# Adding the gathered rows of tiles 5 to 8 on TensorE instead of VectorE, with a ring of 16 rows

## The chip, the cores and the metric

One core of a Trainium2 chip runs the whole program. The metric is the device time of one execution in microseconds (us). The engines are TensorE (PE, matmuls into the PSUM accumulators), VectorE (DVE, elementwise work and reductions), ScalarE (ACT, activations), GpSimd (POOL, here mainly the issuer of the gathers) and SyncE (SP, which issues loads). Each has its own instruction stream; they meet at semaphores. 16 DMA engines carry out all transfers.

## The reference, cut to what matters

The program is one transformer layer: a prompt of 1,024 tokens and 64 sample tokens go through three attention-like branches, a merge and a layer norm, which gives `x1`, and then through the PEER layer. The change touches only the PEER layer:

```python
def block(xb):                                   # 128 tokens
    s = ...                                      # scores of 8 heads x 2 x 128 keys
    s1, i1 = lax.top_k(s[:, :, 0], 16); s2, i2 = lax.top_k(s[:, :, 1], 16)
    top, sel = lax.top_k(all 256 sums, 16)       # -> idx, 8 x 16 experts a token
    g = jax.nn.softmax(top, axis=-1)
    hid = jnp.einsum('thkd,td->thk', u_tab[idx], xb)
    act = g * jax.nn.gelu(hid)
    return jnp.einsum('thk,thkd->td', act, v_tab[idx])
x = layer_norm(ALPHA * x1 + block(x1))
```

Each token picks 128 of 16,384 experts, each with a row of `u_tab` and one of `v_tab` of 1,024 float32 numbers. Everything is in float32.

## The kernel before

Tokens go in nine tiles of 128 (one on each SBUF partition); tile 8 holds the 64 sample tokens twice, so that each half does half of their experts, and needs only 64 rows of work. The front of the network (projections, attention, merge, scores) runs in three groups of 2, 3 and 4 tiles, mostly on TensorE; class `Peer` does the PEER work of tiles whose scores are ready beside the next group's front. `Peer.rest` is what is left when the last front is over: the end of tile 4, which lies in the method's first call, and tiles 5 to 8.

A "row" here is one expert slot of a tile: a gather (`fetch`, L1566) brings for each of the 128 tokens the 8 KB that hold its expert's `u` and `v` side by side, 1 MB in all, into a buffer `row[b]` of 128 x 2048. Four rows make a unit (`ROWS` = 4), 32 units a tile (`UNITS`), 16 in tile 8. There are 8 row buffers. For each row VectorE does:

- the dot (L1754): the `u` half times `x1`, summed along the row into one column of `hid`;
- one unit later the add (L1770): `y += coef * v half`, which also frees the buffer.

In between ScalarE takes the gelu of a unit's four sums (L1654) and VectorE multiplies by the softmax shares (`weigh`, L1760). The order on VectorE is written out in `vector_step`: weigh the unit before, then four times dot of this unit, add of the unit before, with instructions of the next tile's top-k (`next_rounds`) put between them over units 1 to 30 (`EARLY_PARTS`). After unit 0 comes the layer norm of the tile before (`norm`, eight instructions or so), for which ScalarE gives the root. ScalarE also sets `y = ALPHA * x1` for the next tile (L1643), stores the result and, at the end of a tile, loads the next `x1` over the old one (L1637), behind the last dots.

GpSimd issues the gathers in a loop. Before each it waits on the semaphore `added`: row r may be fetched when row r-8 is added. Per unit it copies four indices to a staging buffer (L1577). At a tile's start it takes over the indices (L1590), once the top-k is through, and loads the next scores (L1559). Before tile 8, VectorE first moves the second half of the indices into place (L1871), behind the last dot and add of tile 7, and GpSimd waits for this.

Of the kernel before, what the change touches and what calls it, by code (L numbers as in the profile page):

```python
# [24 lines left out]
P = 128  # L25
# [1448 lines left out]
class Peer:  # L1474
# [15 lines left out]
    def __init__(self, sem, dr, ph, n_tiles, late):  # L1490
        self.dr, self.n_tiles, self.late = dr, n_tiles, late
# [59 lines left out]
    def gather(self, block):  # L1551
# [31 lines left out]
        def tile(pool, n, late=False):  # L1583
            following = not isinstance(n, int) or n < last
            blocks, half = self.units_of(n) // self.BLOCK, LATE // self.BLOCK
            pool.wait_ge(self.picked, self.KSTEP * n + self.KSTEP)
            apart(pool, dr["unwaited"])
            if not following:
                pool.wait_ge(self.halved, 1)
# [3 lines left out]
            if following and not late:  # L1593
                load_score(pool, n + 1)
            start = 0
            if late:
                with pool.Fori(start, half) as i:
                    units(pool, n, i)
                load_score(pool, n + 1)
                start = half  # L1600
            with pool.Fori(start, blocks) as i:  # L1601
                units(pool, n, i)

        @block.gpsimd
        def _(pool):
# [5 lines left out]
            for stop in sorted({0, last, *self.late}):  # L1611
# [6 lines left out]
                n = stop + 1  # L1618

# [13 lines left out]
    def load_x1(self, act, n):  # L1633

        src = self.dr["x1"][n] if isinstance(n, int) else self.dr["x1"][bass.ds(n, 1)].rearrange("a p n -> p (a n)")
        act.wait_ge(self.dotted, ROWS * UNITS * n + 2 * ROWS)
        act.dma_start(self.x1[:], src).then_inc(self.x1_loaded, 16)  # L1637

    def set_y(self, act, n):
        act.wait_ge(self.x1_loaded, 16 * n + 16)  # L1640
        self.dve.wait(act, n - 1, "norm")
        if self.units_of(n) == UNITS:
            act.activation(self.y[:], self.x1[:], ACT.Copy, scale=ALPHA).then_inc(self.y_set, 1)  # L1643
        else:

            for (r, _), scale in zip(self.HALVES, (ALPHA, 0.0)):
                act.activation(self.y[r], self.x1[r], ACT.Copy, scale=scale).then_inc(self.y_set, 1)
# [29 lines left out]
    def scalar_close(self, act):  # L1677

        last = self.n_tiles - 1
        act.wait_ge(self.added, ROWS * UNITS * last + ROWS * (self.units_of(last) + 3))  # L1680
        act.dma_start(self.out[0:NEW, :], self.y[NEW:P, :]).then_inc(self.brought, 16)
        self.finish_tile(act, self.n_tiles - 1)
        self.store_tile(act, self.n_tiles - 1, None)
# [160 lines left out]
    def rest(self, block):  # L1844

        per_tile = UNITS * ROWS
        last = self.n_tiles - 1

        @block.scalar
        def _(act):  # L1850
            n0 = -(-self.a_at // per_tile)
            assert max(self.late) < n0 < last
            self.scalar(act, per_tile, n0 * per_tile)
            with act.Fori(n0, last) as n:
                for j in range(UNITS):
                    self.scalar_unit(act, n, j, True, EARLY_PARTS)
            for j in range(self.units_of(last)):
                self.scalar_unit(act, last, j, True, None)
# [3 lines left out]
        def _(v):  # L1862
            n0 = -(-self.v_at // per_tile)
            self.vector(v, per_tile, n0 * per_tile)
            with v.Fori(n0, last) as n:
                for j in range(UNITS):
                    for k in range(ROWS):
                        self.vector_step(v, n, j, k, True, EARLY_PARTS)
            rows, second = self.HALVES[1]
            v.wait_ge(self.picked, self.KSTEP * self.n_tiles)  # L1870
            v.tensor_copy(self.index_next[rows, 0:self.TKN // 2], self.index_next[rows, second]).then_inc(self.halved, 1)  # L1871
            for j in range(self.units_of(last)):
                for k in range(ROWS):
                    self.vector_step(v, last, j, k, True, None)
            self.vector_close(v)

# [11 lines left out]
def build(nc, dr):  # L1888

    with nc.semaphore("unwaited") as unwaited:  # L1890
# [39 lines left out]
        with ph.ctx, ExitStack() as own:  # L1930
            starts = [sum(x["tiles"] for x in GROUPS[:g]) for g in range(len(GROUPS) + 1)]
            with nc.Block() as block:
# [20 lines left out]
                peer.rest(block)  # L1953
# [103 lines left out]
```

## Time and profile before

| | us |
|---|---|
| median of 3 runs | 5219.49 (5214.43 to 5241.15) |
| the profiled execution | 5217.44 |
| its span | 5215.6 |
| VectorE busy | 3676.9 (70%) |
| TensorE busy | 2732.2 (52%) |
| GpSimd busy | 1502.4 (29%) |
| ScalarE busy | 1161.1 (22%) |
| gathers (queue q0): share of the 16 DMA engines | 58.3%, 1151.42 MB |

Shares over the whole span mix stages: TensorE's work is all in the first three quarters. A time in the trace is counted from the span's start. Tile 5's first dot starts at 3850.04 us and the last row's at 5194.85, so the stretch that the change rewrites is a quarter of the span. A window of the trace gives busy time per engine (number of instructions in brackets), the TensorE clock that was granted (1.0 is 2.4 GHz, 0.5 is 1.2 GHz), the share of time that the DMA engines were busy, and their rate.

### The profile page before, as it was taken

How to read it: one execution, taken by the hardware profiler on the slowest of the kernel's cores; microseconds unless marked ns; L12 is line 12 of the kernel's file. 1: busy time of each engine (PE TensorE's matmuls, PEld its weight loads, DVE VectorE, ACT ScalarE, POOL GpSimd, SP SyncE). 2: the span in 40 equal slices, each digit the busy share in tenths (PEclk: the TensorE clock that was granted, in tenths of full speed). 3: DMA queues.
4: the chain of work that ended last, by engine and by line, in shares of the span. 5: the costliest groups of instructions: out<-in, count | busy, mean ns of one | idle time of the engine just before them, and what ended most of it. 6: DMA issues, size and time to landing. Idle time of an engine off the chain costs nothing. (4 is left out here: it accounts for less than half of the span.)

```text
span 5215.6 us, 35243 instructions
## 1 busy us (share of the span) xinstructions
PE 2732.2 (52%) x8368; PEld 1495.1 (29%) x8368; DVE 3676.9 (70%) x6451; ACT 1161.1 (22%) x1815; POOL 1502.4 (29%) x1385
## 2 busy tenths in 40 slices
PE   8678884457866983456898978977300000000000
PEld 6466642344533332343232323433200000000000
DVE  0111367895766888896454546877799989989988
ACT  0330101582211102695343431211000000000000
POOL 0000033232322343111111112323244444445544
PEclk9789996568978995677898988988655555555555
DMA  5234499778888998657889878989689899899898
GB/s 203 94 133 161 153 379 338 249 254 330 347 345 330 364 389 307 218 195 285 334 320 352 312 279 327 372 337 382 249 305 363 330 355 353 339 358 364 337 353 321
DMA packets 311553, 1579.54 MB, mean 303 GB/s; under 512 B 36407, under 2 KB 95851, under 8 KB 155630
## 3 DMA queue, kind: packets, MB, share of 16 engines
q0 software_dynamic: 158288, 1151.42, 58.3%
q1 hardware_dynamic: 122558, 377.48, 19.2%
q10 hardware_dynamic: 30560, 49.03, 2.5%
q8 instruction: 50, 0.82, 0.1%
q14 instruction: 97, 0.79, 0.0%
HBM read 1526.55 MB, written 50.99 MB: 302 GB/s over the span
## 5 line engine op out<-in xcount | busy, mean ns | idle before, releaser
L1566 POOL DMA_INDIRECT peer_row<-in_peer_uv,peer_staged x1088 | 1344.5, 1236 | 2966.8 <-DVE peer_y L1770 2777.1
L1754 DVE SCALAR_TENSOR_TENSOR peer_row<-peer_row,peer_x 128x1024 f32<-128x1024 f32 x1088 | 1326.5, 1219 | 279.7 <-DMA peer_row<-in_peer_uv,peer_staged 225.4
L1770 DVE SCALAR_TENSOR_TENSOR peer_y<-peer_row,peer_coef,peer_y 128x1024 f32<-128x1024 f32 x1088 | 1391.4, 1279 | 0.2
L1654 ACT ACTIVATE peer_coef<-peer_hid 128x4 f32<-128x4 f32 x272 | 55.8, 205 | 2303.5 <-DVE peer_row L1754 2302.1
L243 PE MATMUL pr_b<-pr_xT,pr_w 128*128 128x256 f32 (+2 forms) x1152 | 390.7, 503 | 106.5 <-DMA pr_xT<-in_xT 76.7
L814 PE MATMUL gs_gp<-gs_xT,gs_w 128*128 128x256 f32 (+2 forms) x1152 | 392.9, 495 | 52.1 <-DMA gs_w<-in_w_gate 47.9
L243 PEld LDWEIGHTS pr_b<-pr_xT,pr_w 128*128 128x128 f32 x1152 | 226.0, 197 | 269.8 <-issue 178.8
L814 PEld LDWEIGHTS gs_gp<-gs_xT,gs_w 128*128 128x128 f32 x1152 | 223.1, 194 | 210.4 <-issue 144.2
L1213 PE MATMUL sa_z<-sa_kc,sa_qpad 128*64 128x512 f32 x512 | 258.4, 664 | 32.5 <-DMA sa_kc<-in_cache_k 32.5
L824 PE MATMUL gs_bp<-gs_brT,gs_w 128*128 128x256 f32 (+2 forms) x768 | 265.7, 495 | 18.2 <-DMA gs_brT<-scratch_mT 13.3
L1003 PE MATMUL rt_b<-mg_zT,rt_w 128*128 128x256 f32 (+2 forms) x768 | 256.2, 498 | 31.9 <-DMA rt_w<-in_w_q 31.9
L1202 PE MATMUL sa_o<-sa_vc,sa_aT 128*64 128x512 f32 x512 | 230.0, 603 | 15.1 <-ACT sa_aT L1311 15.1
L594 PE MATMUL at_aTp<-at_ident,at_soft 128*128 128x128 f32 x288 | 73.5, 382 | 229.6 <-ACT at_soft L669 229.6
L243 PE MATMUL pr_b<-pr_w,pr_xT 128*128 128x512 f32 x432 | 188.7, 598 | 8.9 <-ACT pr_st L284 8.9
L1003 PEld LDWEIGHTS rt_b<-mg_zT,rt_w 128*128 128x128 f32 x768 | 149.6, 195 | 137.9 <-issue 65.1
L1559 POOL DMA_DIRECT2D peer_score<-scratch_scores x9 | 5.0, 555 | 632.5 <-SPq L1948 627.3
L824 PEld LDWEIGHTS gs_bp<-gs_brT,gs_w 128*128 128x128 f32 x768 | 147.3, 193 | 125.7 <-issue 79.1
L922 PE MATMUL mx_mp<-mx_w,mg_zT 128*128 128x512 f32 x288 | 135.0, 630 | 56.0 <-DMA mx_w<-in_w_out 51.6
L434 DVE BATCH_NORM_STATS2 lb_stats<-lb_gv 128x6 f32<-128x512 f32 x9 | 6.2, 689 | 198.7 <-DMA lb_uT<-scratch_uT 198.7
L1577 POOL COPY peer_staged<-peer_index 128x4 uint32 x272 | 145.2, 534 | 2.9 <-POOL peer_index L1590 1.0
L1213 PEld LDWEIGHTS sa_z<-sa_kc,sa_qpad 128*64 128x64 f32 x512 | 75.5, 152 | 206.6 <-issue 205.8
L1654 ACT ACT_TABLE_LOAD x102 | 130.9, 1283 | 15.6 <-DVE peer_out L730 6.9
(199 smaller groups left out, 3682.8 us busy)
## 6 DMA issues: line engine op xcount, KB each, us to landing
sa_kc<-in_cache_k SPq DMA_DIRECT2D x128, 512.0 KB, 8.4
sa_vc<-in_cache_v SPq DMA_DIRECT2D x128, 512.0 KB, 7.4
pr_w<-in_w_in SPq DMA_DIRECT2D x27, 2048.0 KB, 11.0
gs_w<-in_w_gate SPq DMA_DIRECT2D x36, 1024.0 KB, 9.6
rt_w<-in_w_q SPq DMA_DIRECT2D x24, 1024.0 KB, 8.5
peer_row<-in_peer_uv,peer_staged POOLq DMA_INDIRECT x1088, 7.7
gs_w<-in_w_br SPq DMA_DIRECT2D x24, 512.0 KB, 5.3
gs_w<-in_w_br SPq DMA_DIRECT2D x12, 1024.0 KB, 7.8
```

Source lines behind the costliest of these rows:

```text
L243: last = pe.matmul(out, lhsT(k), rhs(k), start=k == 0, stop=k == KD - 1)
L814: last = pe.matmul(gate_ps[j % 2][:, 0:n], wbuf[ug % 3][:, k, mf * P:(mf + 1) * P], xT[:, k, c0:c0 + n], start=k == 0, stop=k == KD - 1)
L824: last = pe.matmul(branch_ps[j % 2][:, 0:n], wbuf[ub % 3][:, k, mf * P:(mf + 1) * P], brT[:, KOFF[b] + k, c0:c0 + n], start=k == 0, stop=k ...
L922: last = pe.matmul(mix_ps[j % 4][:], zT[:, k, n * P:(n + 1) * P], w[:, c, k, :], start=k == 0, stop=k == KD - 1)
L1003: last = pe.matmul(bank[j % 4][:, 0:n], wbuf[u % 3][:, k, b * P:(b + 1) * P], xT[:, k, c0:c0 + n], start=k == 0, stop=k == KD - 1)
L1202: last = pe.matmul(o_ps[:, hf * 512:(hf + 1) * 512], aT[s][:, k * R:(k + 1) * R], vc[s][:, k, hf * 512:(hf + 1) * 512], start=False, stop= ...
L1213: last = pe.matmul(z[s][:], qpad[:, h * R:(h + 1) * R], kc[s][:, :, h * P:(h + 1) * P], start=h == 0, stop=h == HEADS - 1)
L1566: pool.indirect_dma_start(out=self.row[b][:], out_offset=None, in_=dr["peer_uv"], in_offset=bass.IndirectOffsetOnAxis(ap=self.staged[slot] ...
L1577: pool.tensor_copy(self.staged[s][:], self.index[:, bass.ds((i * self.BLOCK + s) * ROWS, ROWS)])\
L1654: act.activation(self.coef[:, c], self.hid[:, c], ACT.Gelu_apprx_tanh).then_inc(self.gelued, 1)
L1754: v.scalar_tensor_tensor(out=self.row[b][:, 0:D], in0=self.row[b][:, 0:D], scalar=1.0, in1=self.x1[:], op0=ALU.mult, op1=ALU.mult, accum_o ...
L1770: v.scalar_tensor_tensor(out=self.y[:], in0=self.row[b][:, D:2 * D], scalar=self.coef[:, col:col + 1], in1=self.y[:], op0=ALU.mult, op1=AL ...
```

## The change

In tiles 5 to 8 the add leaves VectorE. ScalarE makes from each weight column a diagonal matrix of 128x128 (identity times a scale per partition), and TensorE multiplies it with the row's `v` half in two matmuls of 512 columns that sum a whole tile in two PSUM banks (two pairs, used in turn). TensorE now signals `added`. `norm` first adds the two banks to `y`. It now comes after unit 1 of the next tile, and `weigh` after the first dot of the next unit. Eight more row buffers make a ring of 16 (the space is free once the fronts are over), so row r waits for row r-16. `x1` has a second buffer, loaded in unit 3 for the next tile. Indices are staged 32 at a time. The three full tiles are written out one after another on ScalarE and VectorE, where there was a loop.

The functions inside `rest` are, in this order, GpSimd's, TensorE's, ScalarE's (`diagonals` and the unit) and VectorE's (`step`).

```diff
     def norm(self, v, n):
         v.wait_ge(self.added, ROWS * UNITS * n + ROWS * (self.units_of(n) + 3))
+        if n >= self.tail:
+            v.wait_ge(self.y_set, n + 1 if self.units_of(n) == UNITS else n + 2)
+            for hf, part in enumerate(self.y_ps[(n - self.tail) % 2]):
+                c = slice(hf * 512, (hf + 1) * 512)
+                v.tensor_tensor(self.y[:, c], self.y[:, c], part[:], op=ALU.add).then_inc(self.topped, 1)
+            v.wait_ge(self.topped, 2 * (n - self.tail) + 2)
...
-    def vector_close(self, v):
-        n = self.n_tiles - 1
-        self.weigh(v, n, self.units_of(n) - 1)
-        for k in range(ROWS):
-            self.add(v, n, self.units_of(n) - 1, k)
-        self.norm(v, n)
...
+    RING = 16
+    STAGE = 32
...
+            def block_of_rows(n, i, half, first_block):
+
+                pool.tensor_copy(staged[half][:], self.index[:, bass.ds((2 * i + half) * self.STAGE, self.STAGE)])\
+                    .then_inc(staging, 1)
+                pool.wait_ge(staging, per_tile // self.STAGE * (n - first) + 2 * i + half + 1)
+                for s in range(self.STAGE):
+                    at = self.STAGE * half + s
+                    r = per_tile * n + 2 * self.STAGE * i + at
+                    if not first_block or at >= self.RING:
+                        pool.wait_ge(self.added, added_through(r - self.RING))
+                        apart(pool, dr["unwaited"])
+                    elif at < len(self.row):
+                        pool.wait_ge(self.added, added_through(r - len(self.row)))
+                        apart(pool, dr["unwaited"])
+                    pool.indirect_dma_start(
...
+            for n, units in tiles:
+                pool.wait_ge(self.picked, self.KSTEP * n + self.KSTEP)
+                if n == last:
+                    pool.wait_ge(self.halved, 1)
...
+        @block.tensor
+        def _(pe):
...
+                for j in range(units):
+                    for k in range(ROWS):
+                        r = nth(n, j, k)
+                        pe.wait_ge(diaged, r - nth(first, 0, 0) + 1)
+                        for hf, part in enumerate(self.y_ps[(n - first) % 2]):
+                            done = pe.matmul(part[:], diag[r % (2 * ROWS)][:],
+                                             row[place(j, k)][:, D + hf * 512:D + (hf + 1) * 512],
+                                             start=j == 0 and k == 0, stop=j == units - 1 and k == ROWS - 1)
+                        done.then_inc(self.added, 1)
...
+            def diagonals(n, j):
+
+                act.wait_ge(self.weighted, UNITS * n + j + 2)
+                for k in range(ROWS):
+                    r = nth(n, j, k)
+                    act.wait_ge(self.added, added_through(r - 2 * ROWS))
+                    act.activation(diag[r % (2 * ROWS)][:], ident[:], ACT.Copy,
+                                   scale=self.coef[:, ROWS * j + k:ROWS * j + k + 1]).then_inc(diaged, 1)
...
+                    if j or n > first:
+                        diagonals(*((n, j - 1) if j else (n - 1, UNITS - 1)))
+                    act.wait_ge(self.dotted, nth(n, j, 0) + 3 * ROWS)
+                    c = slice(ROWS * j, ROWS * (j + 1))
+                    act.activation(self.coef[:, c], self.hid[:, c], ACT.Gelu_apprx_tanh).then_inc(self.gelued, 1)
+                    if j == 1:
+                        self.finish_tile(act, n - 1)
+                        self.store_tile(act, n - 1, n)
+                    if j == 3:
...
+            def step(n, j, k):
...
+                dot(n, j, k)
+                if k == 0:
+                    self.weigh(v, *((n, j - 1) if j else (n - 1, UNITS - 1)))
+                if n == first and j == 0:
+                    self.add(v, n - 1, UNITS - 1, k)
+                self.next_rounds(ROWS - k)
+                if k < ROWS - 1:
+                    return
+                if j == 0:
+                    self.softmax_take(v, n)
+                if j == 1:
+                    self.norm(v, n - 1)
```

VectorE at the start of tile 8, before (`peer_row0` to `7` are the 8 buffers; L1754 is the dot, L1770 the add):

```order
L1754 SCALAR_TENSOR_TENSOR peer_row0,peer_hid<-peer_row0,peer_x1 128x1024
L1770 SCALAR_TENSOR_TENSOR peer_y<-peer_row4,peer_coef,peer_y 128x1024
L1754 SCALAR_TENSOR_TENSOR peer_row1,peer_hid<-peer_row1,peer_x1 128x1024
L1770 SCALAR_TENSOR_TENSOR peer_y<-peer_row5,peer_coef,peer_y 128x1024
L1754 SCALAR_TENSOR_TENSOR peer_row2,peer_hid<-peer_row2,peer_x1 128x1024
L1770 SCALAR_TENSOR_TENSOR peer_y<-peer_row6,peer_coef,peer_y 128x1024
L1754 SCALAR_TENSOR_TENSOR peer_row3,peer_hid<-peer_row3,peer_x1 128x1024
L1770 SCALAR_TENSOR_TENSOR peer_y<-peer_row7,peer_coef,peer_y 128x1024
L1742 TENSOR_TENSOR peer_share<-peer_share_next,peer_total 64x64 x2
L714 BN_STATS peer_stats<-peer_y 128x6
```

The same place after, from the halving of the indices to the start of tile 7's layer norm (L1981 is the dot, L1761 the weighing, L1780 the addition of a PSUM bank; `tail_x1` is the second `x1` buffer):

```order
L2015 COPY peer_index_next<-peer_index_next 64x64
L1981 SCALAR_TENSOR_TENSOR peer_row0,peer_hid<-peer_row0,tail_x1 128x1024
L1761 TENSOR_TENSOR peer_coef<-peer_coef,peer_share 128x4
L1981 SCALAR_TENSOR_TENSOR peer_row1,peer_hid<-peer_row1,tail_x1 128x1024
...
L1743 TENSOR_TENSOR peer_share<-peer_share_next,peer_total 64x64 x2
L1981 SCALAR_TENSOR_TENSOR peer_row4,peer_hid<-peer_row4,tail_x1 128x1024
L1761 TENSOR_TENSOR peer_coef<-peer_coef,peer_share 128x4
...
L1981 SCALAR_TENSOR_TENSOR peer_row7,peer_hid<-peer_row7,tail_x1 128x1024
L1780 TENSOR_TENSOR peer_y<-peer_y,tail_y00 128x512
L1780 TENSOR_TENSOR peer_y<-peer_y,tail_y01 128x512
L714 BN_STATS peer_stats<-peer_y 128x6
```

The adds are gone, the weighing stands behind the unit's first dot, and the norm has moved down by one unit, behind the two additions. The halving (L1871 before) is still the first instruction of the tile.

ScalarE in a unit of tile 8, before, where all 15 gelus after the first unit's stand in a row:

```order
L1654 ACTIVATE peer_coef<-peer_hid 128x4 x15
```

And after (L1943 makes a diagonal, L1955 is the gelu):

```order
L1943 ACTIVATE tail_diag4<-tail_ident,peer_coef 128x128
L1943 ACTIVATE tail_diag5<-tail_ident,peer_coef 128x128
L1943 ACTIVATE tail_diag6<-tail_ident,peer_coef 128x128
L1943 ACTIVATE tail_diag7<-tail_ident,peer_coef 128x128
L1955 ACTIVATE peer_coef<-peer_hid 128x4
```

Four diagonals of the unit before now stand ahead of each gelu.

## Rows read from the trace of the kernel before

**Rows 1.** The page's busy tenths in 40 slices of 130.4 us each.
```profile
DVE  0111367895766888896454546877799989989988
...
DMA  5234499778888998657889878989689899899898
```

**Rows 2.** Busy time by stretch; columns as in the heading, (x) is a count.
```profile
core 0: us, PE busy (x) PEld busy (x) DVE busy (x) ACT busy (x) POOL busy (x), PEclk, DMA share, GB/s
3863.00:5031.00 1168.00, 0.00 (x0) 0.00 (x0) 1086.02 (x1903) 40.05 (x118) 567.29 (x485) 0.50 0.93 349
5060.00:5180.00 120.00, 0.00 (x0) 0.00 (x0) 106.23 (x141) 2.26 (x11) 60.26 (x55) 0.50 0.99 379
```

**Rows 3.** Groups by line, 3850 to 5200 us: busy, mean, idle time before.
```profile
L1566 POOL DMA_INDIRECT peer_row<-in_peer_uv,peer_staged x444 | 575.5, 1296 | 682.5 <-DVE peer_y L1770 585.6 <-POOL peer_staged L1577 80.4 <-issue 16.4
...
L1754 DVE SCALAR_TENSOR_TENSOR peer_row<-peer_row,peer_x 128x1024 f32<-128x1024 f32 x448 | 547.2, 1221 | 97.2 <-DMA peer_row<-in_peer_uv,peer_staged 78.5 <-DMA peer_x<-scratch_x 15.2
```

**Rows 4.** Timeline, VectorE, tile 6, one row and the next dot.
```profile
4414.68 1.22 DVE L1754 SCALAR_TENSOR_TENSOR peer_row<-peer_row,peer_x 128x1024 f32<-128x1024 f32 x1
...
4415.82 1.28 DVE L1770 SCALAR_TENSOR_TENSOR peer_y<-peer_row,peer_coef,peer_y 128x1024 f32<-128x1024 f32 x1
...
4417.02 1.22 DVE L1754 SCALAR_TENSOR_TENSOR peer_row<-peer_row,peer_x 128x1024 f32<-128x1024 f32 x1
```

**Rows 5.** Timeline, GpSimd: a gather without a wait, and two behind one.
```profile
662.80 0.94 POOL L1566 DMA_INDIRECT peer_row<-in_peer_uv,peer_staged  x1 [0.30 <-issue]
...
691.46 1.53 POOL L1566 DMA_INDIRECT peer_row<-in_peer_uv,peer_staged  x1 [1.71 <-DVE peer_y L1770]
...
4417.91 1.14 POOL L1566 DMA_INDIRECT peer_row<-in_peer_uv,peer_staged  x1 [1.20 <-DVE peer_y L1770]
```

**Rows 6.** Timeline at the start of tile 8: halving, first gather, first dot.
```profile
5008.56 0.19 DVE L1871 COPY peer_index_next<-peer_index_next 64x64 uint32<-64x64 uint32 x1
...
5010.56 0.96 POOL L1566 DMA_INDIRECT peer_row<-in_peer_uv,peer_staged  x1 [0.92 <-POOL peer_staged L1577]
...
5016.15 1.22 DVE L1754 SCALAR_TENSOR_TENSOR peer_row<-peer_row,peer_x 128x1024 f32<-128x1024 f32 x1 [7.20 <-DMA peer_row<-in_peer_uv,peer_staged]
```

**Rows 7.** Timeline, GpSimd: the gather of tile 5's row 4.
```profile
3853.30 1.13 POOL L1566 DMA_INDIRECT peer_row<-in_peer_uv,peer_staged  x1 [8.27 <-DVE peer_y L1770]
```

**Rows 8.** Timeline of the end: last dot, last adds, y's half brought over.
```profile
5194.85 1.22 DVE L1754 SCALAR_TENSOR_TENSOR peer_row<-peer_row,peer_x 128x1024 f32<-128x1024 f32 x1
...
5197.40 5.25 DVE L1770 SCALAR_TENSOR_TENSOR peer_y<-peer_row,peer_coef,peer_y 128x1024 f32<-128x1024 f32 x4
...
5202.68 0.53 ACTq L1681 DMA_DIRECT2D peer_out<-peer_y  x1
```

**Rows 9.** A stretch and a weight load of 128x512 matmuls at the lower clock.
```profile
1663.00:1667.00 4.00, 4.00 (x6) 1.51 (x5) 0.00 (x0) 0.00 (x0) 0.00 (x0) 0.50 0.97 412
...
1665.13 0.34 PEld L243 LDWEIGHTS pr_b<-pr_xT,pr_w 128*128 128x128 f32 x1 [0.52 <-issue]
```

**Rows 10.** Groups by form: a 128x128 activation, a 128x512 sum reading PSUM.
```profile
L669 ACT ACTIVATE at_soft<-at_soft 128x128 f32<-128x128 f32 x16 | 4.9, 309 | 3.0 <-DVE at_soft L648 2.8
...
L956 DVE SCALAR_TENSOR_TENSOR mx_x<-mx_x,mx_mp 128x512 f32<-128x512 f32 x18 | 11.7, 684 | 78.0 <-DMA mx_lnb<-in_ln_b 66.4 <-PE mx_mp L922 11.6
```

**Rows 11.** DMA, 3850 to 5200 us: 40 slices, then issues, KB, us to landing.
```profile
GB/s 301 382 368 367 358 342 352 338 272 362 388 367 318 348 346 368 339 329 379 302 344 368 389 302 380 342 384 372 349 352 350 286 374 388 302 359 381 389 370 298
...
peer_row<-in_peer_uv,peer_staged POOLq DMA_INDIRECT x444, 7.4
...
out_y<-peer_out ACTq DMA_DIRECT2D x4, 512.0 KB, 2.8
...
peer_score<-scratch_scores POOLq DMA_DIRECT2D x2, 1024.0 KB, 7.3
...
peer_x<-scratch_x ACTq DMA_DIRECT2D x3, 512.0 KB, 8.5
```

More of the change, by code:

```diff
@@ L1490, in __init__ @@
     def __init__(self, sem, dr, ph, n_tiles, late):
[L1491 removed]
+        self.dr, self.n_tiles, self.late, self.tail = dr, n_tiles, late, max(late) + 1
         self.lng = ph.sb("lng", [P, D])
@@ L1583, in tile @@
         def tile(pool, n, late=False):
-            following = not isinstance(n, int) or n < last
-            blocks, half = self.units_of(n) // self.BLOCK, LATE // self.BLOCK
+            blocks, half = UNITS // self.BLOCK, LATE // self.BLOCK
             pool.wait_ge(self.picked, self.KSTEP * n + self.KSTEP)
             apart(pool, dr["unwaited"])
-            if not following:
-                pool.wait_ge(self.halved, 1)
             pool.tensor_copy(self.index[:], self.index_next[:]).then_inc(self.indexed, 1)
@@ L1592, in tile @@
             apart(pool, dr["unwaited"])
-            if following and not late:
+            if not late:
                 load_score(pool, n + 1)
@@ L1610, in _ @@
             n = 0
-            for stop in sorted({0, last, *self.late}):
+            for stop in sorted({0, *self.late}):
                 if stop - n > 1:
@@ L1849, in _ @@
         @block.scalar
         def _(act):
[L1851 to L1858, printed above, removed]
+            def diagonals(n, j):
[5 more added lines that the diff above has]
+                                   scale=self.coef[:, ROWS * j + k:ROWS * j + k + 1]).then_inc(diaged, 1)
@@ new lines, in _ @@
+            self.scalar(act, per_tile, first * per_tile)
+            act.wait_ge(ident_loaded, 16)
+            for n, units in tiles:
+                following = self.parts(n)
+                for j in range(units):
+                    if j or n > first:
[7 more added lines that the diff above has]
+                    if j == 3:
+                        act.wait_ge(self.y_stored, 16 * n)
+                        act.sem_inc(self.out_free, 1)
+                        if following:
+                            act.wait_ge(self.dotted, per_tile * n + 2 * ROWS)
+                            act.wait_ge(self.y_set, n)
+                            act.dma_start(self.x1_of(n + 1)[:], dr["x1"][n + 1]).then_inc(self.x1_loaded, 16)
+                    if following and ("share",) in following.get(j, []):
+                        self.exp_shares(act, n + 1)
@@ L1859, in _ @@
+            diagonals(last, tiles[-1][1] - 1)
             self.scalar_close(act)
@@ L1862, in _ @@
         def _(v):
[L1863 to L1866, printed above, removed]
-                    for k in range(ROWS):
[L1868 to L1875, printed above, removed]
+            def dot(n, j, k):
+                v.wait_ge(row_loaded[place(j, k)],
+                          16 * ((nth(n, j, k) - nth(first, 0, 0)) // self.RING + 1))
+                if j == 0 and k == 0:
+                    v.wait_ge(self.x1_loaded, 16 * n + 16)
+                col = ROWS * j + k
+                u = row[place(j, k)][:, 0:D]
+                v.scalar_tensor_tensor(out=u, in0=u, scalar=1.0, in1=self.x1_of(n)[:], op0=ALU.mult, op1=ALU.mult,
+                                       accum_out=self.hid[:, col:col + 1]).then_inc(self.dotted, 1)
@@ new lines, in step @@
+            def step(n, j, k):
+                following = self.parts(n)
+                parts = (following or {}).get(j, [])
+                if k == 0:
+                    if following and j == 0:
+                        self.pick = TopK(self, v, n + 1)
+                    picks = [part for part in parts if part in ROUNDS]
+                    self.rounds = self.pick.parts(picks)
+                    self.rounds_left = sum(ROUNDS[part] for part in picks)
+                dot(n, j, k)
+                if k == 0:
+                    self.weigh(v, *((n, j - 1) if j else (n - 1, UNITS - 1)))
[8 more added lines that the diff above has]
+                    self.norm(v, n - 1)
+                for part in parts:
+                    if part not in ROUNDS:
+                        self.next_shares(v, n + 1, part)
@@ new lines, in _ @@
+            self.vector(v, per_tile, first * per_tile)
+            for n, units in tiles:
+                if n == last:
+                    rows, second = self.HALVES[1]
+                    v.wait_ge(self.picked, self.KSTEP * self.n_tiles)
+                    v.tensor_copy(self.index_next[rows, 0:self.TKN // 2], self.index_next[rows, second])\
+                        .then_inc(self.halved, 1)
+                for j in range(units):
+                    for k in range(ROWS):
+                        step(n, j, k)
@@ L1880 @@
+            self.weigh(v, last, tiles[-1][1] - 1)
+            self.norm(v, last)
 GROUPS = (
@@ L1952, in build @@
                         gate.close(block)
-                peer.rest(block)
+                with (tail_ph := Phase(nc, "tail")).ctx:
+                    peer.rest(block, sem_of(own, "tail", lasting), tail_ph)
 def kernel(**inputs):
```

66 lines of the change are left out of this document (57 added, 9 removed).

## The prediction

> **What bounds the kernel now.** I read the page's 40 slices first. Over the last eleven of them, from 3,781 us on, VectorE is busy 8 to 9 tenths and the DMA engines 8 to 9 tenths [rows 1]; TensorE does nothing there, at a granted clock of 0.50 [rows 2]. This is the stretch that the change rewrites. Two resources near their limit at once need a finer view, so I took stretches. Over tiles 5 to 7 (from 3863 to 5031 us, which is from one setting of y to the third after it, 1168 us or 389 us a tile) VectorE is busy 93% and DMA 93% at 349 GB/s; in the half tile 8, where no top-k work is left, VectorE is busy 89% and DMA 99% at 379 GB/s [rows 2]. So in tiles 5 to 7 VectorE sets the pace and lets DMA run dry now and then; in tile 8 DMA sets it.
>
> The groups by line say who waits. In 448 rows GpSimd sat idle 585.6 us for VectorE's add (L1770), which frees the ring slot that the next gather needs, and VectorE sat idle 78.5 us for gathered rows and 15.2 us for x1 [rows 3]. The timeline gives VectorE's price of a row outside top-k work: dot at 4414.68, add at 4415.82, next dot at 4417.02, so 1.14 + 1.20 = 2.34 us [rows 4]. 128 of them are 300 us; busy in a tile is 0.93 x 389 = 362 us, so top-k, weighing and layer norm take 62 us.
>
> **What the change removes.** The add of a row, 1.20 us on VectorE: 128 x 1.20 = 154 us a tile. VectorE is left with 128 x 1.14 + 62 + two additions from PSUM of 0.68 us [rows 10] = 209 us in a tile of 389. It can't stay the bound. What is late next is the row gathers: 1.0486 MB each (128 x 8 KB).
>
> **The rate of the gathers** is the term that decides, and the trace shows it only where the ring is 8 rows. At 379 GB/s (DMA 99% busy [rows 2]) a row takes 2.77 us; at the best slice of the stretch, 389 GB/s [rows 11], 2.70 us. From the other side: the mean of tiles 5 to 7, 349 GB/s, is 3.00 us, and the fastest this core shows in anything, a large linear load at 412 GB/s [rows 9], is 2.54 us. Nothing excludes either, so 2.54 and 3.00 are the ends. I take 385 GB/s, 2.724 us: just over the level of tile 8, since twice the ring should remove the last idle percent and evens out a late packet.
>
> The Trainium skill ("DMA: Bandwidth & Descriptors", section "Where 436 GB/s comes from") says that transfers between HBM and SBUF are bound by the HBM side at about 358 GB/s for a core. This speaks against the change: the sum below would be 92 us longer by it, 5205 us. The trace does not agree, as 120 us at 379 GB/s show [rows 2]; the measurement decides, and what the rule would do keeps a small chance below.
>
> **Does a ring of 16 rows feed this rate?** 16 x 2.724 = 43.6 us is the time in which a slot must come round. For a unit's first row: three more rows and the next unit's first one must land before its weights are made (4 x 2.72 = 10.9), dot, gelu and weighing take 1.14 + 1.4 [rows 8], a diagonal on ScalarE 0.31 [rows 10], two matmuls at most 2 x 0.86, GpSimd's wake 1.20 [rows 5] and issue 1.30 [rows 3], and the gather 7.4 us from issue to landing [rows 11]. Sum 25 us; 19 us are spare. To use them up, top-k work, the layer norm moved to unit 1 or the 1.4 us of PSUM additions before it would have to hold VectorE for 19 us at a stretch; all such work of a tile is 62 us, spread over 31 units. So the ring stays fed across the tile change too, where it ran dry before (of x1's loads alone 15.2 us [rows 3]). The second x1 buffer, loaded in unit 3, takes these off.
>
> TensorE at its low clock: in a stretch where 1.2 GHz was granted (0.50), 128x512 matmuls follow each other every 0.86 us, with the 0.34 us weight load hidden beside them [rows 9]. Two a row are 1.71 us, below 2.72; even with both loads exposed it is 2.39. So TensorE isn't the bound at either clock, and a unit's four rows are through in 6.9 to 9.6 us of the 10.9 that four gathers take. ScalarE's four diagonals cost 1.2 us a unit: hidden.
>
> GpSimd: with nothing to wait for it issues a row every 0.94 + 0.30 = 1.24 us [rows 5]; with waits its mean issue of 1.30 us [rows 3] and 1.2 us wake make 2.5 us [rows 5], still under 2.72. The copy of 32 indices replaces eight copies of 4: below zero if anything.
>
> **The sum, on the profiled execution** (span 5215.6, time 5217.4, so 1.8 outside; the median of the runs is 2.1 above it). Nothing changes until tile 4's last adds release row 4 of tile 5: its gather starts at 3853.3 as before [rows 7]. It lands 5.6 us later (5010.56 to 5016.15 is such a landing on a queue just emptied [rows 6]): 3858.9.
> - 443 further rows x 2.724 = 1206.7 us.
> - Beside them two loads of scores at 1 MB, three of x1 and four stores at 0.5 MB [rows 11]: 5.5 rows' worth, 15.0 us.
> - One bubble stays. For tile 8 GpSimd waits for the halving of the indices (L1871), which VectorE does after tile 7's last dot in both kernels. From the last landing of tile 7: dot 1.15, 2.0 us from the halving to the first issue, 5.6 to landing [rows 6] = 8.8 instead of 2.7: +6.0.
> - Last landing: 3858.9 + 1206.7 + 15.0 + 6.0 = 5086.6 (before: 5194.8).
> - The end: dot 1.15, gelu and weighing 1.4 [rows 8], a diagonal 0.3, four rows through TensorE at the low clock 6.9, signals 0.3, two PSUM additions 1.4, and then the same 12.9 us that follow the last add at 5202.68 before [rows 8]: 24.3. Before it was 20.8, so this edit by itself costs 3.6 us.
> Span 5110.9, time 5112.7: 105 us (2.0%) below the profile. By tiles: 128 x 2.724 + 5.5 = 354 us instead of 389.
>
> Each 0.01 us in a gather is 4.5 us: 379 GB/s throughout gives 5132, 389 gives 5100, 412 gives 5033, 349 gives 5238.
>
> **Rivals.**
> 1. The stream runs at the linear loads' rate, 2.54 us a row, since a deep queue hides the hiccups: 5033 us. For it: slices already reach 389 with a ring of 8. Against: tile 8 keeps DMA 99% busy and yet has 379, so that the packets themselves take longer than in a linear load.
> 2. The ring does run dry at each tile change and in the top-k units, because weights, diagonals and matmuls are a longer way to a free slot than the add was. Three tile changes and the switch at tile 5 at about 7 us, the idle time of one change now (7.20 [rows 6]), make 28 us: 5141. Against: the 19 us to spare.
> 3. No change: depth doesn't help the gathers and they stay at 349 GB/s, 3.00 us: 5238, with nothing left of the gain. For it: DMA is already 93% busy in tiles 5 to 7, and a busier queue may only mean slower packets. Against: the same engines do 379 in tile 8.
> 4. Slower: GpSimd becomes the bound. Its gather after a wait has taken 1.71 + 1.53 = 3.24 us [rows 5]. If every row cost that, it would be 3858.9 + 443 x 3.24 + 15 + 6.0 + 24.3 + 1.8 = 5341 us. It decides from 3.02 us a row, where the time is 5243. Against: around 4417 us it follows VectorE's 2.34 us with 1.20 + 1.14 [rows 4, 5].
>
> **Chances.** Forecast (2.65 to 2.80 us a row) 0.63, rival 1 0.15, rival 2 0.10, rival 3 0.05, rival 4 0.07. Half a percent either way, 5191 to 5244, is about what a measurement here can't tell from no change. So faster 0.88, same 0.05, slower 0.07. The range takes in the forecast, part of rival 1 and rival 2: 5060 to 5165.
>
> **What would show it.** In tiles 5 to 7: distance of the y settings 354 us, DMA share 0.98 or more at 380 to 390 GB/s, VectorE near 60% and idle for gathered rows, GpSimd waiting for TensorE's matmuls with gathers 20 us or more from issue to landing, the granted clock mostly 0.50 and matmul pairs of 1.7 us, one dip of DMA before tile 8. I'm wrong if DMA shows idle stretches inside tiles (rival 2 or 4, by who is waited for), or if it is full and slow (rival 3).

## The result, and the profile after

The changed kernel takes 5021.7 us (median, 5017.58 to 5027.07), the kernel before 5217.0 (5199.99 to 5241.15) beside it; ratio 0.9623, 95% interval 0.9583 to 0.9663. That is 3.8% less; 2.0% was forecast and 5060 us was the low end of the range. The profiled execution took 5027.07 us (span 5025.3). From the page, the answer to [rows 1]:

```profile
PE   8668785446967785355688887997741877777777
...
DVE  0121277896766887799555455687768676666754
...
PEclk9779897567988897577789898998875898998989
DMA  5233489777989899755888887898977999999988
GB/s 207 97 129 143 166 335 350 280 253 286 364 320 364 331 379 348 284 193 202 325 315 338 317 343 270 329 367 348 362 275 301 421 421 421 421 421 421 421 364 342
```

VectorE has fallen from 8 or 9 tenths to 6 or 7 in most slices, and the DMA engines stand at 421 GB/s in slice after slice; the highest slice of the page before had 389. The answer to [rows 2], the same columns (the records of packets overlap a little, so a share can pass 1.00):

```profile
3900.00:4800.00 900.00, 700.59 (x1413) 288.89 (x1412) 600.50 (x1401) 146.94 (x458) 412.64 (x368) 0.90 1.01 421
4860.00:4980.00 120.00, 92.88 (x191) 38.56 (x190) 65.41 (x117) 22.67 (x65) 52.02 (x48) 0.90 1.01 421
```

1.0486 MB at 421 GB/s is 2.49 us a row. VectorE's timeline shows that pitch, then the change to tile 8 (answer to [rows 6]):

```profile
4830.91 1.23 DVE L1981 SCALAR_TENSOR_TENSOR tail_row<-tail_row,peer_x 128x1024 f32<-128x1024 f32 x1 [1.26 <-DMA tail_row<-in_peer_uv,tail_staged]
...
4833.40 1.23 DVE L1981 SCALAR_TENSOR_TENSOR tail_row<-tail_row,peer_x 128x1024 f32<-128x1024 f32 x1 [1.25 <-DMA tail_row<-in_peer_uv,tail_staged]
...
4834.67 0.19 DVE L2015 COPY peer_index_next<-peer_index_next 64x64 uint32<-64x64 uint32 x1
4842.50 1.22 DVE L1981 SCALAR_TENSOR_TENSOR peer_row<-peer_row,tail_x 128x1024 f32<-128x1024 f32 x1 [7.64 <-DMA peer_row<-in_peer_uv,tail_staged]
```

Who waits for whom, 3860 to 4990 us (us in total, times, longest), the answer to [rows 3]:

```profile
POOL peer_row L1889 <- PE tail_y L1930: 250.7, 116, 12.6
POOL tail_row L1889 <- PE tail_y L1930: 229.8, 116, 8.1
DVE peer_row L1981 <- DMA peer_row<-in_peer_uv,tail_staged: 206.4, 175, 7.6
DVE tail_row L1981 <- DMA tail_row<-in_peer_uv,tail_staged: 184.7, 165, 2.2
...
POOL peer_index L1898 <- DVE peer_index_next L2015: 28.1, 1, 28.1
```

VectorE now waits 391 us for rows (206.4 + 184.7; 78.5 before). GpSimd's 480 us of waiting (250.7 + 229.8) cost nothing, since its gathers lie in the queue for 26 us, where 7.4 us was [rows 11]:

```profile
tail_row<-in_peer_uv,tail_staged POOLq DMA_INDIRECT x224, 25.9
peer_row<-in_peer_uv,tail_staged POOLq DMA_INDIRECT x221, 25.5
```

One more view matters later: DMA from 4790 to 4870 us in 40 slices of 2 us.

```profile
DMA  9999999999999995200000007999999999999999
GB/s 426 422 426 418 418 426 418 422 422 426 418 414 430 414 406 242 94 29 29 33 29 8 4 4 188 393 410 397 418 430 414 438 414 438 414 434 410 434 414 422
```

### The profile page after: what moved, and what is told of

Read it like the earlier page. It is cut to its first block and busy times, and to the rows that moved or that the text cites. A ratio compares the mean times of both kernels' runs of the same rounds, so it can differ in the third digit from the quotient of the medians.

```text
span 5025.3 us, 37447 instructions
## 1 busy us (share of the span) xinstructions
PE 3612.9 (72%) x10160; PEld 1858.7 (37%) x10160; DVE 3168.2 (63%) x6011; ACT 1304.8 (26%) x2263; POOL 1376.7 (27%) x1287
## 5 line engine op out<-in xcount | busy, mean ns | idle before, releaser
L1566 POOL DMA_INDIRECT peer_row<-in_peer_uv,peer_staged x640 | 772.2, 1207 | 2277.7 <-DVE peer_y L1771 2184.4
L1755 DVE SCALAR_TENSOR_TENSOR peer_row<-peer_row,peer_x 128x1024 f32<-128x1024 f32 x640 | 779.1, 1217 | 181.2 <-DMA peer_row<-in_peer_uv,peer_staged 144.5
L1771 DVE SCALAR_TENSOR_TENSOR peer_y<-peer_row,peer_coef,peer_y 128x1024 f32<-128x1024 f32 x640 | 817.2, 1277 | 0.0
L1930 PE MATMUL tail_y<-peer_row,tail_diag 128*128 128x512 f32 x896 | 454.2, 666 | 305.0 <-ACT tail_diag L1943 304.8
L1930 PE MATMUL tail_y<-tail_row,tail_diag 128*128 128x512 f32 x896 | 435.4, 644 | 116.9 <-ACT tail_diag L1943 116.9
L1930 PEld LDWEIGHTS tail_y<-peer_row,tail_diag 128*128 128x128 f32 x896 | 186.1, 213 | 572.1 <-issue 392.6
L1889 POOL DMA_INDIRECT peer_row<-in_peer_uv,tail_staged x224 | 254.5, 1136 | 314.6 <-PE tail_y L1930 250.7
L1889 POOL DMA_INDIRECT tail_row<-in_peer_uv,tail_staged x224 | 259.2, 1157 | 272.1 <-PE tail_y L1930 229.8
L1930 PEld LDWEIGHTS tail_y<-tail_row,tail_diag 128*128 128x128 f32 x896 | 180.4, 206 | 370.7 <-issue 214.6
L1981 DVE SCALAR_TENSOR_TENSOR peer_row<-peer_row,peer_x 128x1024 f32<-128x1024 f32 x128 | 156.5, 1224 | 110.6 <-DMA peer_row<-in_peer_uv,tail_staged 103.7
L1981 DVE SCALAR_TENSOR_TENSOR tail_row<-tail_row,peer_x 128x1024 f32<-128x1024 f32 x128 | 156.6, 1224 | 104.3 <-DMA tail_row<-in_peer_uv,tail_staged 104.0
L1943 ACT ACTIVATE tail_diag<-tail_ident,peer_coef 128x128 f32<-128x128 f32 x448 | 143.1, 390 | 266.8 <-DVE peer_coef L1761 265.3
```

The costliest lines, as they stand in the source:

```text
L1566: pool.indirect_dma_start(out=self.row[b][:], out_offset=None, in_=dr["peer_uv"], in_offset=bass.IndirectOffsetOnAxis(ap=self.staged[slot] ...
L1755: v.scalar_tensor_tensor(out=self.row[b][:, 0:D], in0=self.row[b][:, 0:D], scalar=1.0, in1=self.x1[:], op0=ALU.mult, op1=ALU.mult, accum_o ...
L1771: v.scalar_tensor_tensor(out=self.y[:], in0=self.row[b][:, D:2 * D], scalar=self.coef[:, col:col + 1], in1=self.y[:], op0=ALU.mult, op1=AL ...
L1889: pool.indirect_dma_start(out=row[at % self.RING][:], out_offset=None, in_=dr["peer_uv"], in_offset=bass.IndirectOffsetOnAxis(ap=staged[ha ...
L1930: done = pe.matmul(part[:], diag[r % (2 * ROWS)][:], row[place(j, k)][:, D + hf * 512:D + (hf + 1) * 512], start=j == 0 and k == 0, stop=j ...
L1981: v.scalar_tensor_tensor(out=u, in0=u, scalar=1.0, in1=self.x1_of(n)[:], op0=ALU.mult, op1=ALU.mult, accum_out=self.hid[:, col:col + 1]).t ...
```

## Experiments

The expectations name two theories of why the gathers run at 421 GB/s. **D** (depth): the rate depends on how many gathers are in flight at once. **V** (VectorE): the adds that VectorE no longer makes are what slowed the transfers. "Ahead N" is a kernel in which a gather waits for the add N rows back. The times of the kernel before on the same chips were 5214.9, 5206.8 and 5210.8 us in three sets; ratios are to those.

**Ring of 16, adds back on VectorE** (`ring_only`).

```diff
+ def ring_add(n, j, k):           # called in step() after each dot, one unit late
+     v.scalar_tensor_tensor(out=self.y[:], in0=row[place(j, k)][:, D:2 * D], scalar=..., in1=self.y[:],
+                            op0=ALU.mult, op1=ALU.add).then_inc(self.added, 1)
- def diagonals(n, j): ...         # and TensorE's block, and the two PSUM additions
```

> The ring of 16, the second x1 buffer, the 32-index staging and the written-out tiles stay; the adds go back to VectorE, one unit behind the dots, and the layer norm back behind unit 0. Question: is a gather's rate of 421 GB/s due to how many gathers are in flight (theory D), or to VectorE no longer adding (theory V)? A mean packet time is worked out as 16 engines x 8192 B x DMA share / rate: 342 ns in tile 8 of the kernel before, 315 ns in the changed one. D: about 315 ns everywhere; tile 8 at 420 GB/s, 2.49 us a row; tiles 5 to 7 VectorE-bound at 362 us (before 389); time 5217 - 3 x 27 - 64 x 0.28 = about 5118 us. V: packets stay at 340 ns, tile 8 at 379 GB/s and 2.77 us a row, the time about 5140 us.

Measured: 5115.1 us (5107.01 to 5117.16), ratio 0.981 [0.978, 0.9839].

```profile
3890.00:4950.00 1060.00, 0.00 (x0) 0.00 (x0) 1049.71 (x1843) 40.46 (x116) 501.38 (x393) 0.50 0.94 376
4960.00:5070.00 110.00, 0.00 (x0) 0.00 (x0) 108.15 (x148) 2.26 (x11) 53.29 (x45) 0.50 1.01 421
```

The time is the 5118 us that D expected, not the 5140 of V. In tiles 5 to 7 VectorE is busy 99% and sets the pace. In tile 8, without top-k work, it is still busy 98% with dots and adds, and the gathers run at 421 GB/s beside them, with 26 us from issue to landing, as in the changed kernel. V falls here: the adds don't slow the transfers.

**TensorE's adds, but only 8 rows ahead** (`ahead8`).

```diff
-                    if not first_block or at >= self.RING:
-                        pool.wait_ge(self.added, added_through(r - self.RING))
+                    if not first_block or at >= self.AHEAD:       # AHEAD = 8
+                        pool.wait_ge(self.added, added_through(r - self.AHEAD))
```

> The changed kernel, but gather r waits for the add of row r-8, as before, in the same 16 buffers. So TensorE adds and at most 8 rows are out. D: two to three gathers in flight, as before or fewer; packets of 335 to 350 ns, DMA share below 0.99, tiles of 360 to 400 us, time 5100 to 5230 us. V: packets stay at 315 ns; what is lost is only idle time of the DMA engines, so rate = 421 GB/s x share.

Measured: 5262.6 us (5238.23 to 5273.63), ratio 1.0105 [1.0075, 1.0135]: 1% slower than the kernel before, beyond the interval, though VectorE is free of the adds. That is more than was expected: the top of D's range was 5230 us. The packets, at 342 ns, are those of D and not the 315 ns of V.

```profile
3900.00:4900.00 1000.00, 682.36 (x1299) 278.88 (x1298) 557.93 (x1324) 133.58 (x420) 374.85 (x339) 0.87 0.90 345
5060.00:5180.00 120.00, 86.83 (x158) 35.10 (x156) 49.22 (x88) 13.55 (x46) 44.19 (x41) 0.84 0.91 345
```

VectorE is idle 44% here and the DMA engines are not full: neither bounds. The loop through the ring does: between 3900 and 5100 us GpSimd waits 661 us for TensorE's adds.

**9, 10 and 12 rows ahead.** The same edit with AHEAD = 9, 10, 12.

> The changed kernel with gather r waiting for the add of row r-9. At 8 rows ahead the packets took 342 ns (345 GB/s, 2.7 gathers in flight), at 10 they took 315 ns (421 GB/s, 4.3 in flight). Theory D with a gradual price: about 3.5 in flight, 385 to 400 GB/s, time 5100 to 5150. Theory D with a step (nothing lost as long as every DMA engine's queue stays filled): stretches at 421 between stretches at 350, time nearer to one of its neighbours. Theory V (VectorE's adds slow the packets) would give 315 ns packets here; it has already failed at 8.

> As the last, with r waiting for r-10. In the changed kernel a slot spends 16 x 2.49 - 25.9 = 14 us outside the queue, so at 10 rows 11 us are left in it, a bit over four gathers in flight (before: 7.4 us, three). D: between the two, 400 GB/s or so, packets of 320 to 330 ns, time 5030 to 5100. V: packets of 315 ns, the DMA share 0.98 or more, time within 10 us of the changed kernel's 5022.

> The changed kernel with r waiting for r-12. If four gathers in flight are enough and the rest of the ring is cover for top-k stretches and the tile changes, then the dips that ahead10 still had (rates of 305 to 390 GB/s in 8 of 40 slices) go: at least 415 GB/s over tiles 5 to 7 and the changed kernel's time within 0.1%. If more gathers in flight help further, it is slower than the changed kernel by 10 us or more.

```profile
3900.00:4800.00 900.00, 671.84 (x1318) 275.65 (x1317) 560.07 (x1335) 135.04 (x424) 378.13 (x343) 0.88 0.98 390
```
```profile
3900.00:4850.00 950.00, 723.98 (x1469) 298.12 (x1467) 617.14 (x1427) 151.43 (x473) 434.05 (x385) 0.91 1.00 409
4900.00:4990.00 90.00, 69.67 (x139) 28.27 (x138) 44.91 (x81) 13.34 (x45) 39.32 (x36) 0.91 1.01 421
```
```profile
3900.00:4800.00 900.00, 693.14 (x1405) 285.67 (x1406) 598.64 (x1390) 146.78 (x457) 415.77 (x366) 0.91 1.01 417
```

These are 9, 10 (tiles 5 to 7, then tile 8) and 12 in turn. "In flight" below is the time from issue to landing over the pitch of a row (1.0486 MB by the rate); "mean packet" is 16 engines x 8,192 bytes x share / rate; "slot outside" is N pitches less the time to landing. "Long" is the share of the gathers' 8 KB packets that took over 500 ns, counted in the packet records of the traces.

| ahead | us (ratio, interval) | share, GB/s | landing us | in flight | mean packet ns | long | slot outside us |
|---|---|---|---|---|---|---|---|
| 8 | 5262.6 (1.0105 [1.0075, 1.0135]) | 0.90, 345 | 8.2 | 2.7 | 342 | 5.6% | 16.1 |
| 9 | 5107.9 (0.9801 [0.978, 0.9823]) | 0.98, 390 | 9.2 | 3.4 | 329 | 2.9% | 15.0 |
| 10 | 5035.9 (0.9663 [0.9635, 0.9691]) | 1.00, 409 | 10.7 | 4.2 | 320 | 0.8% | 14.9 |
| 12 | 5019.6 (0.9633 [0.9613, 0.9652]) | 1.01, 417 | 15.7 | 6.2 | 317 | 0.4% | 14.5 |
| 16 (changed) | 5021.7 (0.9623 [0.9583, 0.9663]) | 1.01, 421 | 25.7 | 10.3 | 314 | 0.07% | 14.2 |
| 8, tile 8 before | [rows 2] | 0.99, 379 | 7.7 | 2.8 | 342 | 5.3% | 14.4 |

D stands; with 9 and 10 rows the times fell in the ranges that D gave, and 12 rows are within 0.1% of the changed kernel, as expected if four in flight are enough. The slot's time outside the queue moves little, from 16.1 to 14.2 us; what is left of N pitches is what lies in the queue. From 2.7 gathers in flight to 4.2 the mean rate climbs from 345 to 409 GB/s. Four are enough where nothing disturbs them: in tile 8 `ahead10` runs at 421 GB/s with 11.0 us to landing, 4.4 in flight, and its mean over tiles 5 to 7 is lower only by dips. More rows cover these. Going from 8 to 10 rows takes the ratio from 1.0105 to 0.9663, from 12 to 16 nothing that the totals can tell.

A shallow queue doesn't make every packet longer. The median is 309 ns with 8 rows and 313 with 16; what raises the mean are the few long packets, 0.8 us each on average. Packets just as long follow an empty queue: in the changed kernel the first 16 after the pause before tile 8 take 0.88 us on average. So the mean packet time most likely tells how often a DMA engine had to start anew, and the profile counts such a packet as busy time. That each long packet is such a start is not shown one by one, since the records don't name the engine; in tile 8 of `ahead8`, 12.8 packets are under way on average just before a long one starts, 15.7 before the others.

Depth isn't the whole of it: 2.8 in flight gave 379 GB/s before and 2.7 gave 345 with `ahead8`, at the same 342 ns a packet but with a share of 0.99 and 0.90. TensorE frees four slots in a burst once a unit, VectorE freed one a row, so uneven release is a likely reason; it was not tested by itself.

**Halving tile 8's indices earlier** (`early_halving`): ahead of tile 7's unit 28 instead of behind its last, unit 31.

```diff
-                if n == last:
-                    ... v.tensor_copy(self.index_next[rows, 0:self.TKN // 2], ...).then_inc(self.halved, 1)
+                    if n == last - 1 and j == 28:
+                        ... v.tensor_copy(self.index_next[rows, 0:self.TKN // 2], ...).then_inc(self.halved, 1)
```

> The changed kernel with the halving of tile 8's indices moved from behind tile 7's last dot to ahead of its unit 28, once the top-k is through. The changed trace shows GpSimd waiting 28.1 us for it and 9.1 us between the last dot of tile 7 and the first of tile 8 instead of 2.5. If that gap is all it costs, 6.6 to 8 us go (5014 us); if GpSimd then can't refill the ring in time because rows of tile 8 wait for tile 7's last unit anyway, nothing goes.

Measured: 5009.7 us (5004.71 to 5012.1), ratio 0.9609 [0.9585, 0.9632]; 5014 was expected. The dip before tile 8 is gone: 421 GB/s from 3900 to 4900 us. But its stream ends in a tail. DMA from 4960 to 5000 us in slices of 1 us:

```profile
DMA  9999999999997652100000100000000000000038
GB/s 426 426 410 434 401 418 426 418 426 426 401 434 320 287 229 107 66 33 25 25 25 25 49 25 25 25 8 0 0 0 0 0 0 0 0 0 0 0 82 180
```

And the last two dots of that kernel, from VectorE's timeline:

```profile
4984.37 1.23 DVE L1981 SCALAR_TENSOR_TENSOR tail_row<-tail_row,tail_x 128x1024 f32<-128x1024 f32 x1 [1.27 <-DMA tail_row<-in_peer_uv,tail_staged]
4986.86 1.23 DVE L1981 SCALAR_TENSOR_TENSOR tail_row<-tail_row,tail_x 128x1024 f32<-128x1024 f32 x1 [1.25 <-DMA tail_row<-in_peer_uv,tail_staged]
```

For the last nine microseconds some 25 GB/s are moved, which is a sixteenth of 421 (26.3), while rows still land every 2.49 us. The packet records have one packet under way at a time there, where there were 16. So one DMA engine is behind the other fifteen, and each row is complete only with its share. The changed kernel shows the same before tile 8 (the view above): 29 GB/s from 4824 to 4832 us. It starts tile 8 with all engines level, and so has no such tail at its end.

**One x1 buffer** (`one_x1`).

```diff
-        return self.x1_other if n > self.tail and (n - self.tail) % 2 else self.x1
+        return self.x1                # and the load stands behind the tile's last unit again
```

> The changed kernel with a single x1 buffer, loaded at a tile's end behind its last dots as before. VectorE will wait some 8 us for it at three tile changes. If the ring covers it (gathers are 26 us in the queue, so 8 us of delay leave 18), the time is the same within 0.1%; if a delayed first dot shows through, it is up to 3 x 8 = 24 us longer.

Measured: 5011.6 us (5006.7 to 5022.15), ratio 0.9627 [0.9609, 0.9644], still 421 GB/s: the second buffer is worth nothing that can be measured here. VectorE now waits 16.3 us for x1, in two places, and the gathers already in the queue (26 us from issue to landing) cover it.

**Early halving, and tile 4's last four adds ahead of tile 5's first dot** (`adds_first`). In the changed kernel that dot waits for x1 and the adds wait behind it, so that GpSimd starts no gather from 3849.30 to 3858.60 us (answer to [rows 7]).

```profile
3849.30 0.94 POOL L1889 DMA_INDIRECT peer_row<-in_peer_uv,tail_staged  x1 [1.20 <-DVE peer_y L1771]
3855.17 1.23 DVE L1981 SCALAR_TENSOR_TENSOR peer_row<-peer_row,peer_x 128x1024 f32<-128x1024 f32 x1 [6.67 <-DMA peer_x<-scratch_x]
...
3858.60 1.14 POOL L1889 DMA_INDIRECT peer_row<-in_peer_uv,tail_staged  x1 [8.36 <-DVE peer_y L1771]
```

```diff
+                if n == first and j == 0 and k == 0:
+                    self.weigh(v, n - 1, UNITS - 1)
+                    for kk in range(ROWS):
+                        self.add(v, n - 1, UNITS - 1, kk)
                 dot(n, j, k)
-                if k == 0:
+                if k == 0 and not (n == first and j == 0):
                     ...
-                if n == first and j == 0:
-                    self.add(v, n - 1, UNITS - 1, k)
```

> The version with the early halving (5009.7 us), and tile 4's last four adds moved ahead of tile 5's first dot, which waits 6.7 us for x1 in the changed kernel's trace. They free rows 4 to 7 of the old ring; gathers stopped for 9.3 us there (3849.3 to 3858.6). If the DMA engines ran dry for it, 5 to 8 us go (about 5003 us); if other work filled them, nothing.

Measured: 5015.0 us (4998.31 to 5019.28), ratio 0.9625 [0.9604, 0.9646], where about 5003 was expected: by its total not to be told from the changed kernel or from `early_halving`. These three kernels were therefore timed again beside each other.

> The changed kernel once more, beside the next two kernels on one chip, because the gains looked for there (5 to 10 us) are as large as what two sets of runs of one kernel differ by. Both theories: 5012 to 5025 us; its gathers at 421 GB/s with one dip before tile 8.

> The kernel of early_halving again (tile 8's indices halved three units earlier). If the dip before tile 8 costs what its trace shows (6.6 us), it is 5 to 8 us below the changed kernel timed beside it. If the 12 us seen so far were a difference between two sets of runs, it is within 2 us of it.

> The kernel of adds_first again (early halving, and tile 4's last four adds ahead of tile 5's first dot). From GpSimd's copy of tile 5's first indices to the end of the span it took 1177.1 us against 1180.1 of early_halving, so 3 us below early_again if the stretch before the copy takes the same; what varies before the copy (up to 20 us) may hide this, and then the two are level.

| | us, second set | ratio, interval | copy of tile 5's indices to span end: first, second profile |
|---|---|---|---|
| changed | 5018.5 (5002.52 to 5027.66) | 0.9635 [0.961, 0.966] | 1185.8, 1186.7 |
| + early halving | 5011.0 (5002.89 to 5015.41) | 0.9619 [0.9597, 0.9641] | 1180.1, 1179.9 |
| + adds first | 5001.2 (4993.32 to 5012.93) | 0.9606 [0.9582, 0.963] | 1177.1, 1176.1 |

The last column counts from GpSimd's copy (3839.5, 3836.4; 3830.3, 3831.6; 3822.7, 3823.4 us), and repeats within about 1 us. Early halving gives 5.7 and 6.8 us there, the adds another 3.0 and 3.8. The rest of the differences between profiles, up to 17 us, lies ahead of that copy, in code that these edits leave alone. There each kernel's two profiles agree within about 3 us while the kernels differ by more, and why is not known; so a few microseconds between the totals of two kernels say little. The halving's gain has the same sign in both sets of totals, but the intervals overlap; that of the adds, expected at 3 us and 9.8 by the medians of the second set, was 5 us of loss in the first. Both gains are shown by the traces. The version with both has the lowest single median, 5001.2 us.

By the same measure the changed kernel (1185.8, 1186.7 us) and `one_x1` (1185.2) are level, 12 rows ahead cost 3 to 4 us (1189.6), 10 rows 16 to 17 (1202.7), 8 rows 234 (1420.3); the kernel before takes 1382.2.

## Why the prediction was wrong, by its steps

**VectorE's share: right.** 209 us a tile were forecast without the adds. It is busy 600.5 us of 900, or 67%: 218 us of a tile of 327 to 329.

**The ring feeds the stream: right, and better than forecast.** 25 us were allotted to a slot's way, 17.6 of them outside the queue; it is 14. (The 17.6 are for a unit's first row, the 14 comes from the median landing of all rows, so part of the difference is in what is compared.) Rival 2 did not come about.

**The rate of the gathers: the step that failed.** 2.724 us a row (385 GB/s) were taken, 2.49 were measured, beyond even the fast bound of 2.54. It is rival 1 that happened. The working took "DMA 99% busy at 379 GB/s" for a full queue with only the last percent to gain. A busy share counts the time that packets take, and with 2.8 gathers in flight a packet takes 342 ns on average, in a deep queue 314: 8% of the time hides inside the 99%. The prediction named this ("the packets themselves take longer") and used it against rival 1, though length of packets was just what depth could change. `ahead8` and `ring_only` show that it does: same depth, same 342 ns without any add on VectorE; deep queue, 314 ns with the adds. And the length wasn't that of the packets as such but of the 5.3% long ones: the queue that looked full seems to have kept running dry. A finer view of the kernel before hints at it. In tile 8, from 5060 to 5180 us in slices of 3 us, the rate swings between 306 and 429 GB/s:

```profile
GB/s 352 391 358 374 393 322 325 399 421 415 377 399 404 421 412 306 385 429 358 421 410 399 393 350 369 328 347 410 393 382 391 360 360 363 358 404 396 371 388 330
```

The term in the sum was 448.5 rows x 0.233 = 104.5 us too long.

The trace disagrees once more with the 358 GB/s that the Trainium skill gives for transfers between HBM and SBUF ("DMA: Bandwidth & Descriptors", section "Where 436 GB/s comes from"): 421 GB/s for 900 us. The same page, in its section on measured rates from HBM to SBUF issued by GpSimd, has 341 GB/s for one transfer of 1 MB and 425 for one of 16 MB. These lie close to both ends of the table above (345 and 421), though the page's 1 MB is one transfer and here 2.7 are in flight; for the range they would have been the better guide.

**The rest of the sum.** With 2.49 us a row the forecast would have been 5112.7 - 104.5 = 5008. Row 4's gather started at 3858.60 instead of 3853.30 (+5); GpSimd's copy of tile 5's indices, before the changed stretch, was already 6.1 us later (3839.5 against 3833.4). The bubble before tile 8 was 9.10 - 2.49 = 6.6 us (4833.40 to 4842.50), 6.0 forecast. From the last dot's start at 5001.81 to the end of the span it is 23.5 us; 24.3 were forecast. Of the profile's 5027 us that leaves 14. They lie in tiles 5 to 7: from row 4's landing, near 3864.2 by the same 5.6 us, to the last dot at 4833.40 it is 969 us, where 379 rows and 5 rows' worth of loads and stores make 384 x 2.49 = 956. The late DMA engine fits these 13 us: the others run out of work from 4820 us on, it works until 4833, and the rows wait for it.

**TensorE: the forecast came out right by luck, by two errors that cancel.** The step said 1.71 us for a row's two matmuls at the lower clock, from [rows 9], and that TensorE isn't the bound at either clock. But, first, a 128x512 matmul in float32 is two records in the trace, not one. 448 rows x 2 matmuls stand as 1792 records:

```profile
L1930 PE MATMUL tail_y<-peer_row,tail_diag 128*128 128x512 f32 x896 | 454.2, 666 | 305.0 <-ACT tail_diag L1943 304.8
L1930 PE MATMUL tail_y<-tail_row,tail_diag 128*128 128x512 f32 x896 | 435.4, 644 | 116.9 <-ACT tail_diag L1943 116.9
```

Second, the clock was not 0.50, where it had been while TensorE stood idle, but 0.90 on average. A unit's 16 records take 7.13 us with a weight load every 0.43:

```profile
4400.14 7.13 PE L1930 MATMUL tail_y<-peer_row,tail_diag 128*128 128x512 f32 x16 [1.13 <-ACT tail_diag L1943]
...
4401.10 0.19 PEld L1930 LDWEIGHTS tail_y<-peer_row,tail_diag 128*128 128x128 f32 x1 [0.24 <-issue]
4401.53 0.19 PEld L1930 LDWEIGHTS tail_y<-peer_row,tail_diag 128*128 128x128 f32 x1 [0.24 <-issue]
```

So a row takes 4 x 0.43 = 1.72 us at the higher clock. At the lower one it would be 4 x 0.86 = 3.44 us by the pitch of [rows 9] (0.34 + 0.52), above 2.49: TensorE would have been the bound, and by the formula of rival 4 an estimate of the time is 3858.9 + 443 x 3.44 + 15 + 6.0 + 24.3 + 1.8 = 5430 us. No run here shows that state. Some units start at the lower clock and take 8.83 us, as the next one does (granted clock 0.61 from 4410 to 4414 us), still under the 9.96 of four gathers:

```profile
4410.08 8.83 PE L1930 MATMUL tail_y<-peer_row,tail_diag 128*128 128x512 f32 x16 [2.81 <-ACT tail_diag L1943]
```

The Trainium skill ("FP8 and Floating Point Precision", "TensorE Precision Notes") says that full float32 takes four passes through the array; two records of two passes each would agree with the trace's 0.86 us for 512 columns at the higher clock.

**ScalarE and GpSimd: right.** A diagonal took 390 ns (309 forecast), four of them 1.6 us of a unit's 10. GpSimd issues without a wait every 1.24 us and was never late.

**Parts don't add.** The deep ring alone gives a ratio of 0.981, TensorE's adds alone 1.0105, both together 0.9623. With 8 rows the adds' relief is lost in the longer wait for a slot; with 16 rows and the adds on VectorE, VectorE is full.

**What stays open.** Why DMA engines seem to run dry when two to three gathers are in flight, and why one DMA engine falls about 10 us behind in 384 rows. That an engine which has finished its share must wait for the slowest one before a slot comes free would give idle time in a shallow ring, and 10 us of lead need four rows in flight (4 x 2.49); this was not tested by itself.

## What to carry to other kernels

A DMA share of 99% is not a full queue: work out the mean packet time from share and rate, and compare it with the shortest anywhere; a gap is what more transfers in flight may give. Where packet records can be read, look at the median and the long tail too: a few packets of two to three times the median may be engines that started anew. Count the transfers in flight (landing time over pitch) rather than the buffers, since the slot's time outside the queue is taken off first. And moving work off the busiest engine pays only as far as the loop through the buffers stays short enough; here it cost 1% until the ring grew.

## What the runs showed of the hardware that was not expected

- 8 KB gathers from GpSimd run at 421 GB/s on one core, faster than the large linear load in [rows 9] (412), with 4.4 gathers of 1 MB in flight in tile 8 of `ahead10` and throughout with 10.3; 390 with 3.4, 345 with 2.7.
- The time of a gather's 8 KB packet is 309 to 313 ns at the median, however deep the queue; with 8 rows ahead 5 to 6% take 0.8 us on average, as the first packets after a pause do, and the busy share counts them.
- With a deep queue the 16 DMA engines drift apart: at the end of a stream one of them works alone for 8 to 9 us.
- TensorE works in bursts of 16 records with a pause after each. After 3.79 us idle the granted clock was 0.57 (4390 to 4394 us), then 1.00 from 4394 to 4410, across a pause of 1.13 us, and 0.61 after 2.81 us idle (4410 to 4414). Over 900 us it was 0.90.
